# Eight tiles of SGU value rows projected in the first stage instead of the streamed second stage

**Profiler page.** One profiled execution on the slowest core, in us unless ns is written; L12 is line 12 of the kernel. 1 busy time (PEld: TensorE's weight loads), 2 busy tenths in 40 slices (PEclk: granted clock), 3 DMA queues, 4 the chain that ended last, 5 costly groups with the idle time before them and its releaser, 6 DMA issues. The chain is left out here.

```text
span 3606.0 us, 60756 instructions
## 1 busy us (share of the span) xinstructions
PE 3423.7 (95%) x25652; PEld 3314.4 (92%) x25652; DVE 1767.3 (49%) x2164; ACT 1201.0 (33%) x1417; POOL 871.8 (24%) x1502
## 2 busy tenths in 40 slices
PE   7999999996999999999999899999786799999998
PEld 6999999996999999899999899999774799999997
DVE  6333323224565555566555556655234445554654
ACT  5000000003454444454444445443223433433432
POOL 0000000001344444344444344443012003103112
PEclk9999999998999999999999999999898899999999
DMA  4221111214544555444554554454343555565554
GB/s 159 78 72 72 61 66 72 72 45 162 155 129 137 146 148 157 140 132 134 143 148 137 150 148 127 142 147 141 98 132 122 184 179 175 170 200 174 190 203 136
DMA packets 340131, 485.38 MB, mean 135 GB/s; under 512 B 219394, under 2 KB 288530, under 8 KB 307988
## 3 DMA queue, kind: packets, MB, share of 16 engines
q1 hardware_dynamic: 327044, 451.66, 40.4%
q10 hardware_dynamic: 12240, 28.77, 2.1%
q0 software_dynamic: 576, 1.08, 0.1%
HBM read 407.98 MB, written 73.43 MB: 134 GB/s over the span
## 5 line engine op out<-in xcount | busy, mean ns | idle before, releaser
L601 PE MATMUL st_acc<-st_xh,st_wh 128*128 128x364 f32 (+1 forms) x2688 | 915.2, 340 | 35.7 <-DVE st_wl L551 26.8
L601 PE MATMUL st_acc<-st_xh,st_wl 128*128 128x364 f32 (+1 forms) x2688 | 889.0, 331 | 0.0
L601 PE MATMUL st_acc<-st_xl,st_wh 128*128 128x364 f32 (+1 forms) x2688 | 887.6, 330 | 0.0
L601 PEld LDWEIGHTS st_acc<-st_xh,st_wh 128*128 128x128 f32 x2688 | 511.5, 190 | 46.4 <-issue 22.2
L551 DVE TENSOR_TENSOR st_wl<-st_raw,st_wh 128x2048 fp32r<-128x2048 f32 x168 | 395.0, 2351 | 257.7 <-ACT st_wh L513 257.7
L601 PEld LDWEIGHTS st_acc<-st_xh,st_wl 128*128 128x128 f32 x2688 | 511.1, 190 | 2.0
L601 PEld LDWEIGHTS st_acc<-st_xl,st_wh 128*128 128x128 f32 x2688 | 510.7, 190 | 0.0
L513 ACT ACTIVATE st_wh<-st_raw 128x2048 fp32r<-128x2048 f32 x168 | 321.5, 1914 | 414.6 <-PE st_acc L601 411.8
L175 PE MATMUL fr_acc<-fr_xh,fr_wh 128*128 128x364 f32 x1488 | 328.7, 329 | 0.0
L175 PE MATMUL fr_acc<-fr_xl,fr_wh 128*128 128x364 f32 x1488 | 328.0, 328 | 0.0
L175 PE MATMUL fr_acc<-fr_xh,fr_wl 128*128 128x364 f32 x1488 | 327.9, 328 | 0.0
(11 more groups left out here) (228 smaller groups left out, 5352.0 us busy)
## 6 DMA issues: line engine op xcount, KB each, us to landing
st_raw<-in_w_in SPq DMA_DIRECT2D x168, 1024.0 KB, 5.3
tl_raw<-in_w_proj SPq DMA_DIRECT2D x48, 1024.0 KB, 5.1
tl_raw<-in_w_out SPq DMA_DIRECT2D x48, 1024.0 KB, 4.9
fr_raw<-in_w_in SPq DMA_DIRECT2D x33, 1024.0 KB, 4.8
z<-st_stage SPq DMA_DIRECT2D x144, 182.0 KB, 5.5
z<-fr_stage ACTq DMA_DIRECT2D x33, 548.0 KB, 2.7
tl_gate<-z SPq DMA_DIRECT2D x64, 192.0 KB, 2.5
zrk<-z SPq DMA_DIRECT2D x68, 128.0 KB, 5.3
```

What stands on the lines that cost most here:

```text
L601: mm = pe.matmul(self.acc[s][:, w], wt[s][:, k * P:(k + 1) * P], x[:, k, w], start=(k == 0 and wt is self.wh and x is self.xh), stop=(k == ...
```

**Timings so far.**

| what | value |
|---|---|
| median of three runs | 3604.72 us (3603.9 to 3608.78) |
| span of the profiled execution | 3606.0 us |
| TensorE busy | 3423.7 us (95%) |
| VectorE, ScalarE, GpSimd busy | 49%, 33%, 24% |
| TensorE busy from 1000 to 1400 us (second stage) | 400.00 us, granted clock 1.00 |
| TensorE busy from 2500 to 2700 us (end of the second stage) | 162.53 us, granted clock 0.86 |
| one pass of VectorE over a 128x1092 tile in the first stage (L346) | 1296 ns |

**Task.**

```python
xn = rms_norm(h, norm_g)
z = xn @ w_in
zs = z[..., :D_SHIFT]                      # r, k, v, low-rank rows: token shift, then the recurrence
...
g_r, u, vg, g_g, gate_a, gate_b = jnp.split(z[..., D_SHIFT:], [...], axis=-1)
...
S, y = wkv7_scan(S0, rh, hs(decay), kh, vh, -kk, kk * ah)      # chunked in the kernel
...
vn = layer_norm(vg, sgu_ln_g, sgu_ln_b)
s = chunk_spatial_mix(vn, sgu_w, sgu_b)
yb = (u * s * jax.nn.silu(g_g)) @ w_proj_b
m = jax.nn.sigmoid(gate_a) * ya + jax.nn.sigmoid(gate_b) * yb
return h + m @ w_out, new_shift, S, vn
```

**Patch.** The list of tiles of the first stage gains the eight tiles of `vg` (`T_VG` to `T_GG`), behind its 33, and the list of the stream loses them: 41 tiles and 48 tiles. The slots of the stream are as many as before, 180, so each holds 12.8 k steps in place of 14.93. The new tiles are stored as they come out of the scaling by `rstd`, without shift and gate.

```diff
-NFRONT = T_U
+FRONT = [*range(T_U), *range(T_VG, T_GG)]
+NFRONT = len(FRONT)
...
     def load(self, sp, g, i, s):
         sp.wait_ge(self.lo_ready[s], i)
-        sp.dma_start(self.raw[s][:, :], tile_of(self.wt, g)).then_inc(self.w_loaded[s], 16)
+        sp.dma_start(self.raw[s][:, :], tile_of(self.wt, FRONT[g])).then_inc(self.w_loaded[s], 16)
...
                 for g in range(NFRONT):
                     i, s = g // 2, g % 2
-                    if g >= T_GR:
+                    if T_GR <= g < T_U:
                         act.wait_ge(gm.evacuated[s], i + 1)
                         after(act, out_ready, g)
                         nc.scalar.activation(aux[:, :], stage[s][:, ZO:ZW], ACT.Sigmoid).then_inc(gs_ready, 1)
-                    act.wait_ge(out_ready, g + 1)
-                    act.dma_start(z[g], stage[s][:, :]).then_inc(stored[s], 16)
+                    if g < T_U:
+                        act.wait_ge(out_ready, g + 1)
+                    else:
+                        act.wait_ge(gm.evacuated[s], i + 1)
+                    act.dma_start(z[FRONT[g]], stage[s][:, :]).then_inc(stored[s], 16)
...
-                    else:
+                    elif g < T_U:
                         dve.wait_ge(gs_ready, g - T_GR + 1)
                         dve.tensor_tensor(zs, zs, aux[:, :], MUL).then_inc(out_ready, 1)
...
-        tiles = [*range(T_VG, T_VG + KH), *gated, *range(T_GA, NTILE)]
+        tiles = [*gated, *range(T_GA, NTILE)]
```

**Outcome.** Run time stayed within half a per cent, up by 0.38%.

The changed kernel takes 3616.74 us (median of five runs, 3613.1 to 3624.4); the kernel before, run beside it, 3603.9 us (3602.49 to 3608.78). The ratio is 1.0038, with a 95% interval from 1.0026 to 1.005: slower by about 13 us.

The account below looks back on a forecast made before the run. TensorE was taken to bound both stages, so the added and removed matmuls cancel; 3604.7 - 2.5 at the barrier + 12 for lost cover gives about 3614 us, with 3599 to 3638 holding it 8 times in 10.

Parts of the forecast that it names:

- The two large terms: TensorE's matmuls: eight added tiles cost 191 us in the first stage, 24 units removed save 192 us in the second.
- The end of the first stage: At the barrier, the first stage's last tile loses a sigmoid and a product, gaining some 2.5 us.
- Slack in front of rk: Second stage: less stream before TensorE reads rk cuts slack from 2 to 5 us to -1 to +2; waits cost 8 us.
- Four us more in the sample steps: Sample steps at the end, where TensorE already waits: less stream covers the waiting, costing 4 us.
- the sum of 12 us for the second stage: Second stage: 8 us of new waits in the recurrence's steps plus 4 us in the sample steps.
- The strongest rival: Recurrence chain speeds up with shorter slots, nothing waits, some 8 us more returns: 3596 us; faster by over 0.2% given 0.13.

Follow-up runs that it names:

- the change, second profile: The changed kernel run once more without further edits, for its spread and another profile, beside the kernel before: 3615.46 us, ratio 1.0031.

**Why the prediction was right.**

**The change made the kernel 13 us slower because the thinner stream uncovers a chain of the recurrence.** Fewer projections between the recurrence's steps mean that TensorE comes earlier to a matmul that reads rk, an operand that GpSimd makes in every step, and rk stands in line on GpSimd behind an inversion that itself waits for a trip through DRAM. TensorE's waits for rk rose from 2.5 to 10.7 us. With only the making of rk moved to VectorE the changed kernel took 3605.8 us, against 3615.5 us for the change in the same session and 3604.5 us for the kernel before. The same move in the kernel before gained nothing (3604.0 us). With the same stream dealt so that more of it lies in front of rk, and less behind, save in the last four steps, it took 3598.5 us.

The second stage in the profiles of these kernels, from the stream's first matmul to its last (us):

| kernel | length | TensorE busy | TensorE idle | of it for rk | granted clock |
|---|---|---|---|---|---|
| before | 1837.7 | 1783.7 | 54.0 | 2.5 | 0.98 |
| the change | 1658.9 | 1597.7 | 61.2 | 10.7 | 0.97 |
| the change, second profile | 1659.8 | 1601.2 | 58.6 | 11.0 | 0.97 |
| the change, rk made on VectorE | 1650.0 | 1595.8 | 54.2 | 2.3 | 0.97 |
| the change, more of the stream in front of rk but in the last four steps | 1644.3 | 1598.1 | 46.2 | 0 | 0.97 |

With 191.6 us of matmuls gone, the busy time should be 1592.1 us. It is 4 to 9 us more in the four profiles with the change, at a granted clock of 0.97 in place of 0.98. Most of that stays when the waits for rk are gone, and why it is there was not tried by itself. So the waits for rk are what the two repairs took back, and not all of the 12.8 us by which the second stage fell short in the first profile.

**The two large terms cancel: right.** The prediction set 191 us of added matmuls in the first stage against 192 us fewer in the second. The first stage grew by 190.6 us. The stream lost 1152 matmuls of 0.1663 us, 191.6 us; the second stage became 178.8 us shorter, and the 12.8 us between these two are the loss. The new tiles ran at 0.1664 us for a matmul, the old ones at 0.1661, so the cost does not lie in their new place.

**The end of the first stage gains 2.5 us: right.** The last tile has no sigmoid and no product any more. TensorE's gap at the barrier, in its timeline before and then after:

```profile
847.56 0.64 PE L601 MATMUL st_acc<-st_xh,st_wh 128*128 128x364 f32 x1 [21.33 <-DVE st_wl L551]
```

```profile
1035.78 0.64 PE L584 MATMUL st_acc<-st_xh,st_wh 128*128 128x364 f32 x1 [18.93 <-DVE st_wl L534]
```

**Slack in front of rk from 2 to 5 us down to between -1 and +2, and 8 us of waits: right.** The prediction gave TensorE 24.4 us from the end of a step's 64x64 matrices, from which the inversion starts, to its reading of rk; the median of the 28 ordinary steps (without the start, the two renewals described below and the sample steps) is 24.6, and the median slack fell from 3.5 to 1.6 us. rk itself takes 23.2 us, from 22.0 to 27.1, because two things vary. The trip through DRAM, from the matrices to the first operation of the inversion, takes 7.1 to 10.4 us. And an operation of GpSimd grows by about 2 us when it meets VectorE's pass over the stream's weights: in the trace after, 63 operations of GpSimd took over 0.9 us longer than usual, and all 63 overlapped that pass (73 of 73 before). In one step of the profile after, whose matrices end at 1421.03 us, both came together; GpSimd's timeline and then VectorE's:

```profile
1431.40 0.20 POOL L1003 TENSOR_TENSOR outer<-blocks 32x14 f32<-32x14 f32 x1 [14.94 <-DMA blocks<-inv_a]
...
1445.55 2.54 POOL L823 TENSOR_TENSOR rk<-rk,par_sb 128x256 f32<-128x256 f32 x1
```

```profile
1445.10 2.53 DVE L534 TENSOR_TENSOR st_wl<-st_raw,st_wh 128x2048 fp32r<-128x2048 f32 x1 [1.94 <-ACT st_wh L496]
```

The trip took 10.4 us there, and the last pass of rk 2.54 us in place of 0.61, so TensorE waited 2.44 us. The waits for rk rose from 2.5 to 10.7 us, by 8.2, against the 8 us forecast; 6.3 of the 8.2 lie in the ordinary steps, the rest at the start and in a renewal, a step in which the stream goes on to its next third of the token columns. The Trainium skill, "SBUF — State Buffer", section "Who interferes with whom", says that a VectorE instruction with two SBUF inputs contends with a GpSimd instruction that reads SBUF, and that the port pair they share is an exclusive lock. The trace agrees: all 63 delayed operations started during VectorE's pass and ended 0.15 us (median) after it, and the 63 that were under way when the pass began took their usual time.

**Four us more in the sample steps, for lack of cover: the sum of 12 us for the second stage came out, the parts did not.** In the last steps, which take the sample tokens, TensorE's waits for VectorE rose by 4.0 us (12.1 to 16.1). But its wait for the second half's sample state, in the same place, fell from 13.5 to 2.9 us. 7.0 us of that are the store in front of it, which was no longer held up in the DMA queue by a load of stream weights. The prediction did not see this wait move, in either direction. It also left out the two renewals: they were 60.6 and 63.7 us and are 60.2 and 59.7, so 6 us of the 10.4 that two steps should have lost did not come (a k step, three matmuls, is 0.499 us, and a step has 10.4 fewer). And it had no term for the clock: 5.6 of the stage's 12.8 us are TensorE at work at a lower granted clock. These omissions went opposite ways, so that the total of 3614 us came within 3 us of 3616.7 is in part luck. Why the renewals shorten so little was not tried by itself; with more of the stream dealt in front of rk they take 56.5 us each.

**A figure of the text and the prediction was off.** The pipeline has 37 steps and 185 slots, not 36 and 180: a slot went from 14.53 to 12.45 k steps and lost 1.04 us, not 1.07. Nothing hangs on the difference.

**The strongest rival, 3596 us because the chain speeds up along with its shorter slots, fell short.** rk did come 1.0 us sooner (24.2 to 23.2 us after the matrices, medians), but the distance to its reading shrank by 3.2.

**What to carry to other kernels.**

Work that fills one engine between the steps of a latency chain is also the cover of that chain, and taking it away saves its own time only as long as every result still comes before it is read. Read the slack from the trace, from the end of the producer to the start of the reader, step by step, and look at its smallest values rather than the mean: here a median slack of 1.6 us still cost 7 us in 28 steps, and eight more tiles cost 93. Where the slack is short in one place and long in another, the filler can be dealt unevenly; here that cost nothing in the ordinary steps and paid more than the change had cost. But it shifts the order in an engine's DMA queue, where here a ready store stood behind a load that waited, so look for a new wait at the end of the stage. And look at the granted clock behind a wait: one step here took 2.9 us longer with the same work after nearly the same wait, because the clock fell.

**What the runs showed that was not expected.**

- A store of 1 MB was held 14.3 us in the sync engine's queue behind a weight load that waited for its buffer, and the 15.8 us that had been won in 33 steps were lost in that one wait (19.2 us). Two runs that deal the stream alike in the first 33 steps and otherwise in the last four, one with this wait and one without, took 3617.9 and 3598.5 us.
- The changed kernel spreads more from run to run (3613.1 to 3624.4 us) than the one before (3602.5 to 3608.8). The slower of its executions show a lower mean granted clock: 0.973 in the one of 3613.1 us, 0.970 at 3619.7, 0.968 at 3624.4. Both of its profiles are of quick executions, so in which steps the slow ones lose their time is open.
